# A decoder layer on eight cores: the input's four quarters issued by ScalarE instead of SyncE

## Chip, cores and metric

The kernel runs on 8 cores of one Trainium2 chip, one program on all of them, each core with its own data. The metric is the device time of the slowest core in microseconds.

## What is computed

One layer (DEPTH is 1) of a decoder trunk on 512 tokens of width 1024, in float32: a native sparse attention mixer, then a gated MLP with a causal convolution of width 3, each behind an RMSNorm and with a residual, then a last RMSNorm. Cut to what matters:

```python
for i in range(DEPTH):
    h = rmsnorm(x, attn_norm[i])
    x = x + nsa_mixer(h, nsa_w_in[j], nsa_cmp_pos[j], nsa_cmp_w1[j], nsa_cmp_w2[j], nsa_w_out[j])
    x = x + conv_glu_mlp(rmsnorm(x, mlp_norm[i]), mlp_w_up[i], mlp_conv_w[i], mlp_conv_b[i], mlp_w_down[i])
return rmsnorm(x, final_norm)

def nsa_mixer(h, w_in, cmp_pos, cmp_w1, cmp_w2, w_out):
    q, kc, vc, ks, vs, kw, vw, gate_logit = jnp.split(h @ w_in, splits, axis=-1)
    k_cmp = compress(kc, cmp_pos[0], cmp_w1[0], cmp_w2[0])
    v_cmp = compress(vc, cmp_pos[1], cmp_w1[1], cmp_w2[1])
    ...
    return o @ w_out
```

`rmsnorm(x, g)` is x * rsqrt(mean(x*x)) * g. The attention has three branches (compressed blocks, selected blocks, a window), mixed by sigmoid gates; with 512 tokens all 8 blocks are selected.

## The kernel before

Each core makes the output of 64 tokens. Keys and values need all earlier tokens, so each core loads the whole input window `xT` (128 partitions x 8 x 512, 2 MB) and projects it itself. All weights lie in HBM as 102 tiles of 128 x 1024 float32 (0.5 MB each), in the order of their use: 4 tiles for compressed keys and values (`N_KCVC`, tiles 0 to 3), 8 for queries, 4 for keys, 8 for the compression, 4 for values, 8 for the output, 44 for the MLP up, 22 down. They go through a ring of 10 slots (`slot_of`), which 14 more slots join once the split operands are done with.

Some tiles are "split": the product is made in three passes of a rounded format, with the weights as a high part `wh` and a low part `wl`, and the normed input as `hT_h` and `hT_l`. ScalarE makes the high parts (`high(i)`, L510) and the hT_h copies (L536, 8 of them, two for each quarter of the input); VectorE makes the low parts (`lows`, L660; hT_l, L673). TensorE's `project` (L898 to L900) makes 24 matmuls for each split tile, and for tile 0 it waits before each third one for the next hT_l. The norm's factor is applied behind the products, so that its sums (`sq`, L543) come later.

The order of the work at the start is set by each engine's program. On SyncE: tile 0, the four quarters of the input (`x_part`, each 128 rows of 4 KB, each with its own semaphore `x_in[i]`), tiles 1 to 9 without a wait, and from tile 10 on each tile behind a wait for the slot's last user. On ScalarE: the vectors (`vec`), a table load, the high part of tile 0, w_gate, the eight hT_h copies (each pair behind its quarter), the high part of tile 1, the tables `tab`, `w2k` and `w2v`, then the squares. ScalarE's transfers go through a DMA queue of their own, q10 in the profile; SyncE's are q1. Both queues are served by the core's 16 DMA engines.

Of the kernel before, what the change touches and what calls it, by code (L numbers as in the profile page):

```python
# [135 lines left out]
def slot_of(n):  # L136

    first_late = N_OUT + RING
    if n < first_late:
        return n % RING, n - RING if n >= RING else None  # L140
    if n < first_late + LATE:
        return RING + n - first_late, None
    return slot_of(n - RING - LATE)[0], n - RING - LATE
# [8 lines left out]
def split_index(n):  # L152

    return SPLIT.index(n)
# [9 lines left out]
def build(nc):  # L164
    x_d = nc.dram_tensor("xT", [P, KT, T], F32, kind="ExternalInput").ap()
# [11 lines left out]
    with ExitStack() as ctx:  # L177
# [8 lines left out]
        def at(off, name, shape, dt=F32):  # L186
            assert off + size(shape) <= nc.sbuf_usable_end, (name, off)
            return nc.alloc_sbuf_tensor_at(name, shape, dt, offset=off)
# [6 lines left out]
        def sem(name):  # L195
            return ctx.enter_context(nc.semaphore(name))
# [26 lines left out]
        xT = at(off, "xT_s", [P, KT, T])  # L223
# [42 lines left out]
        x_in = [sem(f"x_in{i}") for i in range(4)]  # L266
# [42 lines left out]
        def wait_low(eng, i):  # L309

            eng.wait_ge(dve_low, i + 1)

        def wait_used(eng, n):

            if n in SPLIT:
                eng.wait_ge(split_used, split_index(n) + 1)
            else:
                eng.wait_ge(whole, WHOLE.index(n) + 1)
# [48 lines left out]

        @block.sync
        def _(sp):
            def x_part(i):  # L370
                sp.dma_start(xT[:, 2 * i:2 * i + 2, :], x_d[:, 2 * i:2 * i + 2, :]).then_inc(x_in[i], 16)

            for n in range(N_END):
                s, before = slot_of(n)
                if n == 1:

                    for i in range(4):
                        x_part(i)
                if before in SPLIT:

                    wait_low(sp, split_index(before))
                elif before is not None:
                    wait_used(sp, before)
                elif s == RING:

                    wait_used(sp, N_V + 3)
                sp.dma_start(slots[s][:, :], w_d[n]).then_inc(slot_in[s], 16)
                if n == N_V:
                    sp.dma_start(x1[:, :], xq_d).then_inc(own_in, 16)
                    sp.dma_start(x1h[:, :], xh_d).then_inc(own_in, 16)  # L390
                if n == N_DOWN:

                    sp.wait_ge(o_ready, PAIRS)
                    sp.dma_start(fgain[:, :], fg_d).then_inc(fgain_in, 16)
            sp.wait_ge(out_done, 1)
            sp.dma_start(out_d, result[:, :]).then_inc(stored, 16)
            sp.wait_ge(stored, 16)
# [99 lines left out]
        def _(act):  # L497
            a = nc.scalar
            a.dma_start(vec[:, :], vec_d).then_inc(vec_in, 16)

            act.wait_ge(const_ready, 1)
            a.activation(table_first[:, :], ones[:, 0:1], ACT.Copy)
# [764 lines left out]
```

## Time and profile before

| | |
|---|---|
| time, median of 3 runs (lowest to highest) | 261.17 us (261.17 to 261.75) |
| the profiled execution's own time | 259.81 us |
| its span on the slowest core, core 7 | 258.0 us |
| spans of the eight cores | 256.7 to 258.0 us |
| busy: TensorE, VectorE, ScalarE, GpSimd | 92%, 39%, 26%, 22% |
| DMA | 57.92 MB, mean 224 GB/s over the span |

The span runs from the first to the last instruction on a core; the execution's own time holds what lies around it too. Busy shares are means over the whole span. A DMA issue stands on the queue of its engine (SPq, ACTq) with the time that the issue took; when its data landed is told apart from that. In the views, L and a number is a line of the kernel; in the changed kernel lines behind the change have smaller numbers.

### The profile page before, as it was taken

To read this page: it belongs to the slowest core of one execution; us is meant where nothing else is said; L and a number is where in the kernel's file an instruction comes from. 1 tells how busy PE (TensorE), PEld (TensorE's weight loads), DVE (VectorE), ACT (ScalarE), POOL (GpSimd) and SP (SyncE) were. 2 spreads that over 40 slices of the span, in tenths; PEclk is the share of its full clock that TensorE was granted. 3 is DMA by queue.
4 is the path that set the end of the run, shared out by engine and by line. 5 is a ranking of instruction groups with operands and counts; after the bars stand their busy time and mean duration, and the time that the engine had idled before them with its cause. 6 is when DMAs were issued, how large, how long until landed. Compare 5 with 4: busy or idle time off the path is not lost.

```text
span 258.0 us, 3615 instructions; the slowest of 8 cores (256.7 to 258.0 us)
## 1 busy us (share of the span) xinstructions
PE 237.5 (92%) x1429; PEld 125.9 (49%) x1429; DVE 99.6 (39%) x248; ACT 68.4 (26%) x131; POOL 56.5 (22%) x111
## 2 busy tenths in 40 slices
PE   0199999999999999999999998899999999999991
PEld 0177872278889975645886421222322323243330
DVE  3486538303451545694333101200526161648002
ACT  3478014065210214654244100101021212122001
POOL 3010060004960002256700000010505050534000
PEclk9999999999999999999999999999999999999997
DMA  6999954996203897020005999999999999999301
GB/s 143 289 362 343 332 184 128 305 311 215 83 4 90 272 270 265 0 84 0 0 0 166 331 314 337 335 346 348 324 297 331 339 346 342 337 317 316 133 0 41
DMA packets 16576, 57.92 MB, mean 224 GB/s; under 512 B 1840, under 2 KB 2480, under 8 KB 16560
## 3 DMA queue, kind: packets, MB, share of 16 engines
q1 hardware_dynamic: 15840, 56.50, 67.3%
q10 hardware_dynamic: 720, 1.20, 1.7%
q8 instruction: 11, 0.18, 0.3%
q14 instruction: 5, 0.04, 0.1%
HBM read 57.43 MB, written 0.26 MB: 224 GB/s over the span
## 4 chain that ended last, share of the span: by engine, by line
PE 58%; issue 21%; POOL 7%; DMA 5%; DVE 5%; ACT 2%; SPq 1%; POOLq 0%; DVEq 0%
POOL conv L469 7%; PE bank L1071 7%; PE bank L909 6%; PE bank L994 6%; PE bank L898 5%; DMA xT_s<-xT 5%; PE bank L899 5%; PE bank L900 5%; PE bank L1138 4%; PE bank L911 4%; PE bank L1089 3%; PE bank L1011 3%; PE bank L973 3%; PE bank L1145 2%; DVE prob L732 2%
## 5 line engine op out<-in xcount | busy, mean ns | idle before, releaser
L1138 PE MATMUL bank<-slot,hT 128*64 128x512 f32 (+1 forms) x192 | 43.1, 569 | 0.6 <-DVE hT L827 0.6
L898 PE MATMUL bank<-hT_h,wh 128*128 128x512 f32 x64 | 26.3, 411 | 12.4 <-DVE hT_l L673 12.1
L469 POOL TENSOR_SCALAR conv<-uT,vec 128x64 f32<-128x64 f32 x44 | 18.6, 439 | 48.5 <-ACT uT L517 48.5
L900 PE MATMUL bank<-hT_l,wh 128*128 128x512 f32 x64 | 25.7, 401 | 0.0
L899 PE MATMUL bank<-hT_h,wl 128*128 128x512 f32 x64 | 25.7, 401 | 0.0
L1138 PEld LDWEIGHTS bank<-slot,hT 128*64 128x64 f32 x192 | 11.6, 136 | 27.1 <-issue 25.7
L855 DVE SCALAR_TENSOR_TENSOR conv<-uT,vec,conv 128x64 f32<-128x64 f32 x88 | 21.1, 282 | 8.8 <-POOL conv L469 3.7
L1145 PE MATMUL bank<-slot,hT2h 128*32 128x512 f32 (+1 forms) x192 | 23.9, 569 | 0.0
L510 ACT ACTIVATE wh<-slot 128x1024 fp32r<-128x1024 f32 x12 | 12.7, 1055 | 37.6 <-DMA slot<-weights 27.7
L660 DVE TENSOR_TENSOR wl<-slot,wh 128x1024 fp32r<-128x1024 f32 x12 | 16.4, 1370 | 14.6 <-ACT wh L510 14.6
L898 PEld LDWEIGHTS bank<-hT_h,wh 128*128 128x128 f32 x64 | 12.5, 196 | 15.4 <-issue 12.1
L1162 PE MATMUL bank<-slot,aT 128*64 128x512 f32 x88 | 19.3, 594 | 0.0
L452 POOL TENSOR_TENSOR blk<-c,vec 128x256 f32<-128x256 f32 x16 | 13.4, 881 | 24.5 <-PE bank L947 24.5
L425 POOL TENSOR_TENSOR rstd_tok<-meansq,half_pow 128x6 f32<-128x6 f32 (+2 forms) x3 | 2.6, 872 | 72.3 <-DVE meansq L833 42.0
L522 ACT ACTIVATE prob<-prob,mn 128x512 f32<-128x512 f32 (+1 forms) x17 | 12.2, 717 | 11.6 <-DVE mn L732 11.6
L994 PEld LDWEIGHTS bank<-blk,slot 128*128 128x128 f32 x128 | 14.4, 192 | 0.1
L994 PE MATMUL bank<-blk,slot 128*128 128x128 f32 x128 | 14.5, 275 | 0.0
L436 POOL TENSOR_SCALAR bias<-tab 128x512 f32<-128x512 f32 (+1 forms) x9 | 6.5, 738 | 34.9 <-DVE mn L732 34.9
L1071 PE MATMUL bank<-wh,hT_h 128*128 128x512 f32 x32 | 14.1, 441 | 0.0
L900 PEld LDWEIGHTS bank<-hT_l,wh 128*128 128x128 f32 x64 | 12.5, 195 | 2.7
L899 PEld LDWEIGHTS bank<-hT_h,wl 128*128 128x128 f32 x64 | 12.5, 196 | 2.5
L732 DVE CUSTOM_DVE_ANT_0 prob<-bank,bias 128x512 f32<-128x512 f32 (+1 forms) x17 | 11.1, 684 | 6.2 <-PE bank L973 4.1
(171 smaller groups left out, 291.6 us busy)
## 6 DMA issues: line engine op xcount, KB each, us to landing
slot<-weights SPq DMA_DIRECT2D x102, 512.0 KB, 12.5
xT_s<-xT SPq DMA_DIRECT2D x4, 512.0 KB, 10.8
tab<-positions ACTq DMA_DIRECT2D x1, 673.5 KB, 9.1
x<-x_own SPq DMA_DIRECT2D x1, 256.0 KB, 8.6
fgain<-final_gain SPq DMA_DIRECT2D x1, 256.0 KB, 11.8
out<-result SPq DMA_DIRECT2D x1, 256.0 KB, 2.1
wg<-w_gate ACTq DMA_DIRECT2D x1, 192.0 KB, 9.3
w2k<-w_k ACTq DMA_DIRECT2D x1, 128.0 KB, 10.7
```

Of the source, the lines that this page charges most:

```text
L469: g_.tensor_scalar(conv[:, c % 2, side, b, :], uT[:, c % 2, side, b, HALO:Q], vec[:, V_TAP + 2 * 2 * FT + m:V_TAP + 2 * 2 * FT + m + 1], v ...
L660: v_.tensor_tensor(wl[:, r, :], slots[slot_of(SPLIT[i])[0]][:, :], wh[:, r, :].bitcast(F32), ALU.subtract).then_inc(dve_low, 1)
L732: v_.tensor_tensor_reduce(prob[r, n, :], tr[n % 2][r, :], bias[r, i % BIASES, :], 1.0, 10 * MASKED, ALU.add, ALU.min, mn[r, n:n + 1]).then ...
L855: v_.scalar_tensor_tensor(conv[:, c % 2, side, b, :], uT[:, c % 2, side, b, tap:tap + OWN], gain(V_TAP + tap * 2 * FT + m), conv[:, c % 2, ...
L898: t_.matmul(dst[:, :], wh[:, s, c], hT_h[:, k, :], start=(k == 0), stop=False)
L899: t_.matmul(dst[:, :], wl[:, s, c], hT_h[:, k, :], start=False, stop=False)
L900: m = t_.matmul(dst[:, :], wh[:, s, c], hT_l[:, k, :], start=False, stop=(k == KT - 1))
L994: m = t_.matmul(bank[2 * c + h][:, 0:P], w, blk[:, c, m_, :, :].rearrange("p g n -> p (g n)"), start=(m_ == 0), stop=(m_ == CJ - 1))
L1071: m = t_.matmul(bank[t][:, :], h_[:, k, ts], w_[:, s, 512 * kk:512 * kk + 512], start=(k == 0 and h_ is hT_h and w_ is wh), stop=(k == KT ...
L1138: t_.matmul(bank[c % 2][OWN * z:OWN * z + OWN, 0:w], hT2[:, k, :], side(k, z), start=(k == 0), stop=(k == KT - 1))
L1145: m = t_.matmul(bank[2 + c % 2][r:r + HTOK, 0:w], hT2h[:, kk, :], side(kk, z), start=(kk < 2), stop=(kk >= KT - 2))
L1162: m = t_.matmul(sc[0][OWN * h:OWN * h + OWN, :], aT[:, f, :], slots[slot_of(N_DOWN + f)[0]][:, 512 * h:512 * h + 512], start=(f == 0), sto ...
```

## The change

The four quarters are issued by ScalarE, right behind the vectors and ahead of the table load. SyncE issues weight tiles alone; its first ten have no wait between them. All waits on `x_in` and all users of the input stay as they are.

```diff
         @block.sync
         def _(sp):
-            def x_part(i):
-                sp.dma_start(xT[:, 2 * i:2 * i + 2, :], x_d[:, 2 * i:2 * i + 2, :]).then_inc(x_in[i], 16)
-
             for n in range(N_END):
                 s, before = slot_of(n)
-                if n == 1:
-
-                    for i in range(4):
-                        x_part(i)
                 if before in SPLIT:
...
             a = nc.scalar
             a.dma_start(vec[:, :], vec_d).then_inc(vec_in, 16)
+            for i in range(4):
+                a.dma_start(xT[:, 2 * i:2 * i + 2, :], x_d[:, 2 * i:2 * i + 2, :]).then_inc(x_in[i], 16)
 
             act.wait_ge(const_ready, 1)
             a.activation(table_first[:, :], ones[:, 0:1], ACT.Copy)
```

The start of SyncE's program before; `slot_117` is the first slot of the ring, so the rows behind the branch are tile 0, the input, tiles 1 to 4:

```order
L368 UNCONDITIONAL_BRANCH
L387 DMA slot_117<-weights 128x1024
L371 DMA xT_s<-xT 128x1024 x4
L387 DMA slot_118<-weights 128x1024
L387 DMA slot_119<-weights 128x1024
L387 DMA slot_120<-weights 128x1024
L387 DMA slot_121<-weights 128x1024
```

The same place in the changed kernel:

```order
L368 UNCONDITIONAL_BRANCH
L380 DMA slot_117<-weights 128x1024
L380 DMA slot_118<-weights 128x1024
L380 DMA slot_119<-weights 128x1024
L380 DMA slot_120<-weights 128x1024
L380 DMA slot_121<-weights 128x1024
L380 DMA slot_122<-weights 128x1024
```

The input's row is gone from SyncE, and tile 1 follows tile 0. The start of ScalarE's program before:

```order
L499 DMA vec<-vectors 128x224
L502 ACT_TABLE_LOAD
L502 ACTIVATE table_first<-ones 128x1
L510 ACTIVATE wh<-slot_117 128x1024
L530 DMA wg<-w_gate 128x384
L536 ACTIVATE hT_h<-xT_s,vec 128x512 x8
L510 ACTIVATE wh<-slot_118 128x1024
```

And in the changed kernel:

```order
L492 DMA vec<-vectors 128x224
L494 DMA xT_s<-xT 128x1024 x4
L497 ACT_TABLE_LOAD
L497 ACTIVATE table_first<-ones 128x1
L505 ACTIVATE wh<-slot_117 128x1024
L525 DMA wg<-w_gate 128x384
L531 ACTIVATE hT_h<-xT_s,vec 128x512 x8
```

The four issues stand ahead of the table load and of w_gate's issue; nothing else on ScalarE changes its place.

## Rows read from the trace of the kernel before

**Rows 1.** Waits of TensorE: who waited for whom, us in total, times, longest.

```profile
PE bank L898 <- DVE hT_l L673: 12.1, 1, 12.1
PE bank L1166 <- ACT sq L647: 1.6, 1, 1.6
```

**Rows 2.** Windows: length, busy time by engine, clock, DMA share, GB/s; MLP, 190 to 235 us.

```profile
190.00:235.00 45.00, 45.00 (x292) 14.17 (x290) 19.31 (x78) 8.00 (x16) 13.39 (x32) 1.00 1.00 332
```

**Rows 3.** Waits of SyncE's queue, the longest in total.

```profile
SPq L387 <- PE bank L1145: 48.4, 22, 4.9
```

**Rows 4.** Chain that ended last, core 7, start: start us, us, what.

```profile
2.57 12.97 DMA xT_s<-xT
...
15.57 1.34 ACT hT_h L536 x2
16.91 0.99 ACT wh L510
...
17.92 2.07 DVE wl L660
```

**Rows 5.** The same chain on core 2, start.

```profile
3.34 13.08 DMA slot<-weights
...
16.45 1.07 ACT wh L510
```

**Rows 6.** Timeline, first 6 us: start us, us, engine, line, what [idle before, releaser].

```profile
0.72 0.40 ACTq L499 DMA_DIRECT2D vec<-vectors  x1
...
1.17 2.17 SPq L371 DMA_DIRECT2D xT_s<-xT  x4
...
3.38 26.15 SPq L387 DMA_DIRECT2D slot<-weights  x13
...
5.47 1.06 ACT L510 ACTIVATE wh<-slot 128x1024 fp32r<-128x1024 f32 x1 [2.82 <-DMA slot<-weights]
5.48 0.33 ACTq L530 DMA_DIRECT2D wg<-w_gate  x1
```

**Rows 7.** Tiles 3 and 4: issue in the timeline; below each, us to landing.

```profile
4.92 0.78 SPq L387 DMA_DIRECT2D slot<-weights  x1
...
slot<-weights SPq DMA_DIRECT2D x1, 512.0 KB, 14.6
...
5.75 0.76 SPq L387 DMA_DIRECT2D slot<-weights  x1
...
slot<-weights SPq DMA_DIRECT2D x1, 512.0 KB, 15.6
```

**Rows 8.** DMA queues: packets, MB, share; 20.9 to 24.5 us, then 2.6 to 4.9.

```profile
q10 hardware_dynamic: 126, 0.64, 54.6%
q1 hardware_dynamic: 140, 0.51, 43.4%
...
q1 hardware_dynamic: 140, 0.52, 65.8%
q10 hardware_dynamic: 135, 0.11, 31.0%
```

**Rows 9.** Windows, as rows 2, at the start; the last two figures are the DMA's.

```profile
5.45:10.28 4.83, 0.00 (x0) 0.00 (x0) 1.23 (x1) 1.06 (x1) 0.00 (x0) 1.00 0.87 227
10.28:15.54 5.26, 3.42 (x8) 2.81 (x9) 3.75 (x6) 3.93 (x6) 0.00 (x0) 1.00 1.01 358
...
19.49:21.38 1.89, 1.60 (x8) 1.13 (x7) 0.49 (x1) 1.89 (x4) 0.00 (x0) 1.00 1.04 367
```

**Rows 10.** Windows of the first projection; the first busy time and count are TensorE's.

```profile
12.10:16.09 3.99, 3.97 (x9) 3.16 (x10) 3.27 (x5) 2.72 (x5) 0.00 (x0) 1.00 1.02 396
16.09:19.58 3.49, 3.49 (x16) 2.69 (x14) 3.07 (x3) 2.88 (x6) 1.07 (x1) 1.00 0.97 325
```

**Rows 11.** DMA of the first 15.54 us, all queues.

```profile
DMA packets 1252, 3.85 MB, mean 248 GB/s; under 512 B 131, under 2 KB 387, under 8 KB 1252
```

**Rows 12.** DMA queues, 5.6 to 9.9 us, the only row for data.

```profile
q1 hardware_dynamic: 263, 0.96, 84.4%
```

## Prediction

> **What bounds the kernel now.** I read three views in this order. First the list of what TensorE waited for: it waited once for long, 12.1 us at the very start for hT_l (L673), and the next longest wait is 1.6 us at the very end [rows 1]. In between TensorE has no gap worth naming: 45.00 of 45 us busy in the stretch from 190 to 235 us, although the DMA engines are busy there with a share of 1.00 [rows 2]. Weight tiles are not late there: it is SyncE that waits, 48.4 us in 22 waits, for TensorE to free slots [rows 3]. So whatever moves TensorE's start moves the end by about as much, and nothing later can absorb it.
>
> Second, the chain that ended last, read from zero, says what makes the start. On core 7 it is the fourth quarter of the input, issued at 2.57 us and 12.97 us under way, until 15.54; then the last two hT_h copies from 15.57 (1.34 us), the high part of the second weight tile on ScalarE (1 us), its low part on VectorE from 17.92 (2.07 us), and then, at 20.0, the second projection [rows 4]. On core 2 the same chain goes through the second weight tile instead: it landed at 3.34 + 13.08 = 16.42 us, and its high part began at 16.45 [rows 5]. The high part `high(1)` thus has two conditions, which came in together: input quarter 3 plus 1.36 us of hT_h (16.9 on core 7), and weight tile 1 (16.4 on core 2).
>
> Third, the issues. SyncE hands over weight tile 0, then the four quarters in 2.17 us from 1.17, then tiles 1 to 13 from 3.38. ScalarE hands over the vectors at 0.72, and w_gate at 5.48 [rows 6]. Weight tile 3 was issued at 4.92 and took 14.6 us, so it landed at 19.5; tile 4, issued at 5.75, took 15.6 and landed at 21.4 [rows 7]. Before 19.5 us, then, these had landed: tiles 0 to 3, four quarters, the vectors and w_gate.
>
> **The change, part by part.**
>
> *Issue times.* The quarters leave SyncE and follow the vectors on ScalarE. Their issues cost SyncE 2.17 us for four [rows 6]; I price them the same on ScalarE. ScalarE's table load (L502) and its first high part come after them, but ScalarE sat idle for 2.82 us before that high part, waiting for tile 0 [rows 6]. 2.17 us fit in there; were they twice as long, 1.5 us would stick out, and hT_h waits for the first quarter much longer than that. Cost: 0. The quarters' own issue stays where it was, from about 1.15 us. Gain: 0. SyncE issues tile 1 some 2.2 us earlier; that one lands early and stops being a condition of `high(1)`, which by itself saves nothing on core 7, where the quarter is the later one.
>
> *Order of transport.* This is the term that decides. Before, the quarters stood ahead of tiles 1 to 9 in one queue (q1). Now they stand in q10, and q1 has up to ten tiles ready from the start, so the 16 DMA engines have rows of both queues to move. What they do then is in the trace: while the positions table was under way, from 20.9 to 24.5 us, q10 moved 126 packets and q1 140; while the vectors were, from 2.6 to 4.9 us, 135 and 140 [rows 8]. That is turn by turn, one row each, whatever the rows' size. Quarters and tiles both have 128 rows of 4 KB. So quarter k lands about when tile k+1 does, and the fourth quarter only after 4 quarters and 4 more tiles.
>
> In bytes: the fourth quarter is in after tile 0, the vectors (0.11 MB), 4 quarters and 4 tiles, 9 x 0.524 + 0.11 = 4.83 MB. The set that had landed at 19.5 us before was 8 x 0.524 + 0.11 + 0.20 (w_gate, which is now behind the quarters in q10) = 4.50 MB. The other 0.33 MB at the 367 GB/s of the stretch behind that [rows 9] take 0.9 us. Fourth quarter: 20.4 us in place of 15.5, **+4.9 us**. Then hT_h, high and low parts follow as before, since `high(1)` stands behind the hT_h copies in ScalarE's program, and the second projection starts near 24.9.
>
> The Trainium skill ("DMA: Bandwidth & Descriptors", Queues, rings and completion order) says that an engine drains a whole packet, typically 9 to 17 descriptors, from one queue before it goes to the next. By that a tile's or a quarter's share of 8 rows would go in one turn, the fourth quarter could be through before tile 4, and the loss would be one tile (0.524 MB, 1.4 us) less, +3.5. The rows above interleave more finely than that, 126 against 140 over 3.6 us, so I keep the row by row figure.
>
> *TensorE's pace.* The first 9 matmuls took 3.99 us (0.44 each), the next 16 took 3.49 us (0.22 each), granted clock 1.00 in both stretches [rows 10]; 1.00 is the 2.4 GHz level, so the slow start stands only in the spacing. With the quarters coming 3 to 5 us apart, the first projection runs in pieces, and TensorE may still be slow when the second begins. Bounds: 0, if the pieces (10 us at the slow pace) suffice, to 9 matmuls x 0.22 us = 2.0. I take 0: from the third quarter on there is work without a gap, and its first projection ends before the low part is ready.
>
> *What else moves.* w_gate, the positions and w2 are issued later by the same 5 us; their users on TensorE and GpSimd come later by as much. Tiles 5 to 13 move no sooner or later, as the bytes ahead of them are the same.
>
> Sum: +4.9 us. The profiled execution took 259.81 us (span 258.0), so it would become 264.7; it was 1.4 us under the median of the runs, 261.17, and from that I forecast **266.1 us**.
>
> **How far that can be off.** Downward: from 5.45 to 10.28 us the engines moved only 227 GB/s at a share of 0.87, against 358 from 10.28 to 15.54 [rows 9]. If rows of two queues beside each other fill that dip, 1.10 MB go in 3.1 us rather than 4.8: -1.8. Turns of whole packets: -1.4. Both: +1.7, 262.9. Upward: 126 against 140 for four quarters lets in half a tile more, +0.7; the slow pace, +2.0. Both: +7.6, 268.8.
>
> **Rivals.**
>
> *ScalarE's queue is served first (no change).* If q10 were served ahead of q1, the quarters would be in as early as before, 0.5 us earlier without w_gate among them; tile 1 would then follow 1.3 us later, as before, and be the condition of `high(1)`. 260.7 us, within the measurement. Against it: 135 to 140 and 126 to 140 [rows 8]. 6%.
>
> *Two queues move more (faster).* Place: the first 15 us. The fourth quarter must land before about 15.4 us, with 4.83 MB, from the first rows near 2 us: 360 GB/s from the first byte, and all 16 engines ending together. Before, 3.85 MB had moved by 15.54 [rows 11] for the 2.93 MB of tile 0, vectors, w_gate and quarters that had landed, since some engines run ahead of others. At the 367 GB/s of the best stretch the quarter would land at 15.2 us; at 10% more, 404, at 14.0 and, with hT_h behind it, the high part would begin at 15.3 in place of 16.9: -1.6, 259.6 us. For it: the dip. Against it: no stretch of rows 8 or 9 with two queues moves more than one with one. 5%.
>
> *ScalarE's transfers are held behind SyncE's backlog (much slower).* w_gate was issued at 5.48 us, and from 5.6 to 9.9 us every packet on the data queues was q1's, not one q10's [rows 6, 12]. So something ahead of the queues held it for 4.4 us while SyncE had seven transfers pending. If the quarters are caught likewise, the fourth ends up to 4.4 us later: +9.3, 270.5 us. It decides if q10 shows a gap behind the vectors. Against it: the vectors' rows started at once beside tile 0's, and ScalarE has handed over its last quarter by about 3 us, when SyncE has five or six tiles pending. The Trainium skill ("Perfetto Trace Analysis", DMA Instruction — HWDGE) says that one descriptor generator is shared by the two issuing engines and locked by one at a time, with a buffer that can fill. The trace agrees in the 4.4 us; the issue of w_gate itself took 0.33 us, so no lock shows there. 8%.
>
> **Numbers.** The half share has 81% and gives the forecast; 262.9 to 268.8 are its bounds, and the three rivals lie outside. I call 0.3%, 0.8 us, what a measurement here can tell from no change. Slower by over that: 81 + 8 = 89%; within: 6%; faster: 5%.
>
> **What the changed profile would show.** In the chain from zero: the fourth quarter, issued near 2.5 us by ScalarE, landing near 20.4, and no weight tile between it and the second projection. TensorE's first wait 12 us or so as before, and further waits of some 2 to 3 us each for hT_l (L668 now) before 24 us. In any stretch from 5 to 20 us about as many packets on q10 as on q1. Later stretches alike, moved by 5 us. Wrong it is if q10 has clearly more packets than q1 there, if the stretch before 10 us moves 350 GB/s, or if TensorE's later waits shrink by what the start lost.

## The result and the profile after

The changed kernel takes 268.13 us (median of 4 runs, 267.6 to 268.46) against 261.46 us (261.17 to 261.78), +6.7 us; the ratio of the runs is 1.0264, 95% interval 1.0243 to 1.0284. Forecast were +4.9 us, 266.1 us, and a range from 262.9 to 268.8. Slower it is, inside the range, by more than the forecast. All times here and below are of executions in which neither die was slowed; two of the version with w_gate late, 303.38 and 301.37 us with one die at a clock of 0.81 to 0.87, stand outside.

The chain that ended last, changed kernel, core 7, from zero (start us, us, what), answers to [rows 4]:

```profile
2.12 1.18 ACTq L494
3.33 18.88 DMA xT_s<-xT
22.23 0.34 ACT hT_h L531
22.60 0.80 ACTq L535
...
24.04 0.48 ACT wh L505
24.54 2.11 DVE wl L655
26.69 0.50 PE bank L893
27.19 0.23 PE bank L894
```

The fourth quarter is handed over at 3.33 us and lands at 22.21, 6.67 us later than the 15.54 before. hT_h, the high part and the low part follow as they did, and the second projection starts at 26.69, 6.7 us later. This core's span went from 258.0 to 264.7 us: again 6.7. From the second projection's start to the end it is 238.0 us in both, so the start's loss arrives at the end whole. No weight tile stands in the chain.

The two queues between 7 and 20 us (packets, MB, share), changed kernel, core 4, the slowest of the profiled execution, answer to [rows 8]:

```profile
q10 hardware_dynamic: 560, 1.96, 52.7%
q1 hardware_dynamic: 564, 2.04, 46.8%
```

Half and half to within 1%, with rows of one size. On this core tile 4 landed at 20.3 us and the fourth quarter at 21.9; on core 7 21.4 and 22.2. So the quarter came behind the fourth tile that went along with it. Counts and landings alone do not say how long a turn is: turns of eight rows would be half and half, too. The order of the packets in the trace does. The next packet of an engine starts 3 or 4 ns ahead of the recorded end of a row; where exactly one packet starts there, the queue had changed in 6902 of 6913 cases (eight cores, 7 to 20 us; behind the small packet that completes a transfer the start looked for is 5 to 6 ns later). At a wrong offset it changes in about half. So the turns are single rows. By the turns of whole packets that the Trainium skill states ("DMA: Bandwidth & Descriptors", Queues, rings and completion order) the quarter could have come ahead of the tile; the trace decides for single rows.

The windows of core 4, with the columns of [rows 2], show two things that the forecast had not:

```profile
10.28:15.54 5.26, 2.90 (x6) 1.84 (x6) 1.69 (x3) 1.82 (x4) 0.00 (x0) 1.00 0.99 291
15.54:19.49 3.95, 3.42 (x8) 2.67 (x9) 2.56 (x4) 1.64 (x3) 0.00 (x0) 1.00 1.02 295
...
26.00:32.00 6.00, 5.59 (x15) 4.41 (x16) 4.18 (x4) 4.29 (x7) 0.00 (x0) 0.56 0.97 329
```

The engines are busy (0.99, 1.02) but move 291 and 295 GB/s; before, core 7 moved 358 in the first of these and 367 in the stretch that I priced by [rows 9]. The cores differ much here. In the mean of all eight the first stretch is as before (315 GB/s for 314), and it is the second that is slower, 300 for 350. And TensorE's granted clock is 0.56 from 26 to 32 us: for most of the second projection it is at the lower of its two levels. The same core's chain shows it in the spacing of the matmuls, 0.43 us for core 7's 0.23:

```profile
3.26 18.66 DMA xT_s<-xT
...
24.27 2.10 DVE wl L655
26.41 0.80 PE bank L893
27.21 0.43 PE bank L894
27.63 0.43 PE bank L895
```

Its second projection started 0.3 us before core 7's, and its span is 2.0 us longer, 266.7. Ahead of the fall TensorE had waited: what it waited for on core 4 (us in total, times, longest) answers to [rows 1]:

```profile
PE bank L893 <- DVE hT_l L668: 15.3, 3, 11.5
PE bank L1161 <- ACT sq L642: 1.5, 1, 1.5
...
PE bank L893 <- DVE wl L655: 0.8, 1, 0.8
```

One wait of 12.1 us has become three of 15.3 together, the last of 2.1 us from 21.4 to 23.5.

### The profile page after: what moved, and what is told of

It reads as the page before. It is cut to its first block, busy times and chain, and to the rows that moved or that the text cites. A ratio compares the mean times of both kernels' runs of the same rounds, so it can differ in the third digit from the quotient of the medians.

```text
span 266.7 us, 3615 instructions; the slowest of 8 cores (263.6 to 266.7 us)
## 1 busy us (share of the span) xinstructions
PE 242.5 (91%) x1429; PEld 128.4 (48%) x1429; DVE 99.2 (37%) x248; ACT 68.2 (26%) x131; POOL 58.6 (22%) x111
## 4 chain that ended last, share of the span: by engine, by line
PE 57%; issue 20%; DMA 7%; POOL 7%; DVE 5%; ACTq 1%; ACT 1%; POOLq 0%; DVEq 0%
DMA xT_s<-xT 7%; POOL conv L462 7%; PE bank L1066 7%; PE bank L904 6%; PE bank L893 5%; PE bank L989 5%; PE bank L894 5%; PE bank L895 5%; PE bank L1133 4%; PE bank L906 3%; PE bank L1084 3%; PE bank L1006 3%; PE bank L968 2%; PE bank L1140 2%; DVE prob L727 1%
## 5 line engine op out<-in xcount | busy, mean ns | idle before, releaser
L893 PE MATMUL bank<-hT_h,wh 128*128 128x512 f32 x64 | 28.3, 442 | 16.1 <-DVE hT_l L668 15.3
L894 PE MATMUL bank<-hT_h,wl 128*128 128x512 f32 x64 | 27.6, 431 | 0.0
L895 PE MATMUL bank<-hT_l,wh 128*128 128x512 f32 x64 | 27.2, 425 | 0.0
L893 PEld LDWEIGHTS bank<-hT_h,wh 128*128 128x128 f32 x64 | 13.3, 208 | 21.1 <-issue 11.5
L505 ACT ACTIVATE wh<-slot 128x1024 fp32r<-128x1024 f32 x12 | 12.6, 1052 | 31.2 <-DMA slot<-weights 21.7
L655 DVE TENSOR_TENSOR wl<-slot,wh 128x1024 fp32r<-128x1024 f32 x12 | 16.0, 1338 | 12.3 <-ACT wh L505 12.1
L445 POOL TENSOR_TENSOR blk<-c,vec 128x256 f32<-128x256 f32 x16 | 14.4, 944 | 23.4 <-PE bank L942 23.4
L895 PEld LDWEIGHTS bank<-hT_l,wh 128*128 128x128 f32 x64 | 13.6, 212 | 3.1
L429 POOL TENSOR_SCALAR bias<-tab 128x512 f32<-128x512 f32 (+1 forms) x9 | 7.6, 858 | 33.9 <-DVE mn L727 33.9
L894 PEld LDWEIGHTS bank<-hT_h,wl 128*128 128x128 f32 x64 | 13.5, 210 | 2.5
L1066 PE MATMUL bank<-wh,hT_h 128*128 128x512 f32 x32 | 14.1, 441 | 0.0
L727 DVE CUSTOM_DVE_ANT_0 prob<-bank,bias 128x512 f32<-128x512 f32 (+1 forms) x17 | 11.1, 684 | 6.2 <-PE bank L968 4.1
## 6 DMA issues: line engine op xcount, KB each, us to landing
fgain<-final_gain SPq DMA_DIRECT2D x1, 256.0 KB, 13.9
```

Of the source, the lines that this page charges most:

```text
L655: v_.tensor_tensor(wl[:, r, :], slots[slot_of(SPLIT[i])[0]][:, :], wh[:, r, :].bitcast(F32), ALU.subtract).then_inc(dve_low, 1)
L893: t_.matmul(dst[:, :], wh[:, s, c], hT_h[:, k, :], start=(k == 0), stop=False)
L894: t_.matmul(dst[:, :], wl[:, s, c], hT_h[:, k, :], start=False, stop=False)
L895: m = t_.matmul(dst[:, :], wh[:, s, c], hT_l[:, k, :], start=False, stop=(k == KT - 1))
L1066: m = t_.matmul(bank[t][:, :], h_[:, k, ts], w_[:, s, 512 * kk:512 * kk + 512], start=(k == 0 and h_ is hT_h and w_ is wh), stop=(k == KT ...
```

## Experiments

The theory: the quarters lose what the tiles that move along with them take. Rivals: ScalarE's queue is slow or held by itself, or two queues slow each other; for the part over the forecast, the rows' layout in HBM; for the slowest core, the clock. Each ratio is to runs of the kernel before taken beside the experiment (medians 260.68 to 260.99 us) and estimated from all runs, so it is not quite the quotient of two medians. Landing times below, where no core is named, are means over the eight cores of one traced execution: the fourth quarter landed at 14.9 us before and at 21.8 in the changed kernel, tile 1 at 16.5 before.

**One queue, the changed kernel's order.**

```diff
-                if n == 1:
-
-                    for i in range(4):
-                        x_part(i)
+                if 2 <= n <= 5:
+                    x_part(n - 2)
```

(in the kernel before, with w_gate's issue moved behind `high(1)`.)

> All on SyncE's queue, in the order in which things landed in the changed kernel (tile 0, tile 1, quarter 0, tile 2, quarter 1, ... tile 4, quarter 3); w_gate is issued behind the second high part. Theory (order of transport alone: what lies ahead of the fourth quarter in bytes): the fourth quarter still lands at 21 to 21.8 us (4.83 MB ahead of it, only w_gate's 0.2 MB gone), time 267.0 to 267.9. Rival (two queues beside each other slow the transport, or ScalarE's issue holds the quarters): it lands at 20.4 or sooner, time 266.3 or less.

Measured: 268.32 us, 1.0299 of the kernel before (1.025 to 1.0347). The fourth quarter landed at 21.4 us (20.5 to 23.4). Chain, core 7:

```profile
6.96 15.04 DMA xT_s<-xT
...
24.35 2.10 DVE wl L658
26.49 0.50 PE bank L896
```

With ScalarE out of it and one queue alone, the whole loss is there (the time is even a little over the expected range; in the profiled execution cores 2 and 5 lost 2.3 us behind a fall of the clock). So it isn't the issuing engine and not the second queue: it is the order in which rows reach the engines.

**No tile ahead of the quarters.**

```diff
+                if n == 1:
+                    sp.wait_ge(x_in[1], 16)
```

(in the changed kernel's loop on SyncE.)

> The changed kernel, but SyncE waits for quarter 1 to have landed before it issues tile 1 and the rest. Theory (tiles that share the engines): quarters 0 and 1 go alone, the fourth lands at 15 to 16 us, second projection near 20 to 20.8, time 260.8 to 262.2. Rival (a transfer issued by ScalarE is slow by itself or is held): the fourth quarter still at 19 or later, time 265 or more.

Measured: 260.97 us, 1.0016 (0.9994 to 1.0038): the loss is gone, and ScalarE still issues the quarters. Chain, core 7:

```profile
1.64 9.63 DMA xT_s<-xT
11.29 6.91 DMA slot<-weights
18.22 1.07 ACT wh L507
19.32 1.24 DVE wl L657
20.60 0.50 PE bank L895
```

The fourth quarter landed at 13.9 us, earlier than expected and 1.1 us earlier than before; now tile 1, issued behind quarter 1 and landed at 18.2 on this core (16.4 in the mean), is the condition of the high part. What the one gains the other gives back. (Behind quarter 1 tile 1 does share the engines: 0.17 MB of it had moved when the fourth quarter landed.)

**Two tiles ahead.** The same wait, on quarter 3, ahead of tile 3 (`if n == 3: sp.wait_ge(x_in[3], 16)`).

> The changed kernel, but SyncE issues tiles 0 to 2 at once and waits for quarter 3 to have landed before tile 3. Theory (the loss grows with the bytes of tiles let in among the quarters): 3.79 MB ahead, between the two ends; fourth quarter at 17.3 to 18.3 us, time 263.4 to 264.8. Rival (any company at all costs the whole loss): 21 us or later, time 267 or more.

Measured: 263.31 us, 1.0101 (1.0068 to 1.0134), fourth quarter at 16.8 us (16.0 to 17.5). A little sooner and cheaper than expected, but between the ends as the theory has it: with no, two and four tiles among the quarters, the fourth lands at 13.9, 16.8 and 21.8 us, 1.5 us for each of the first two tiles and 2.5 for each of the next two. The next two look dearer because nothing holds back what follows them: when the fourth quarter landed, 3.14, 4.03 and 5.81 MB had moved in all, so in the changed kernel some engines had gone on to tiles behind the fourth. By the megabyte it is 3.3 and 2.8 us. The rival, by which any company costs the whole loss, falls.

**Contiguous quarters, order of before and of the change.** The quarters' 4 KB rows lie 16 KB apart in HBM; here the host lays each quarter out in one piece.

```diff
-    x_d = nc.dram_tensor("xT", [P, KT, T], F32, kind="ExternalInput").ap()
+    x_d = nc.dram_tensor("xT", [4, P, KT // 4, T], F32, kind="ExternalInput").ap()
...
-                sp.dma_start(xT[:, 2 * i:2 * i + 2, :], x_d[:, 2 * i:2 * i + 2, :]).then_inc(x_in[i], 16)
+                sp.dma_start(xT[:, 2 * i:2 * i + 2, :], x_d[i]).then_inc(x_in[i], 16)
```

(in the kernel before; the same for ScalarE's issue in the changed kernel.)

> The kernel before, with the input laid out in HBM so that each quarter is one contiguous 512 KB (before, its 4 KB rows lie 16 KB apart). Theory (rows 16 KB apart are what makes the transport dip at 5 to 8 and 10 to 13 us, and with it the quarters late): no stretch under 300 GB/s behind 6 us, fourth quarter near 13 us, time 1.5 to 2.5 us under the kernel before. Rival (the dips come from eight cores starting at once, whatever they read): fourth quarter at 14.2 to 15.6 as before, time within 0.8 us of the kernel before.

> The changed kernel with the same contiguous layout of the quarters. Theory (the 1.5 to 2 us by which the loss is larger than the half share alone gives come from the rows' pitch): fourth quarter at 19.5 to 20.5, time 1.5 to 2.5 us under the changed kernel, near 266. Rival (they come from the engines' running apart): fourth quarter at 21 to 22.5, time 267.3 to 269.

Measured in the order of before: 260.72 us, 0.9983 (0.9961 to 1.0005); fourth quarter at 14.0 us in place of 14.9, second low part done 1.0 us sooner in the mean, but no gain in the time that is clear of the noise. From 5.45 to 10.28 us 276 GB/s moved in the mean of the eight cores and from 10.28 to 15.54 308, against 262 and 314 before: the dips of the first 13 us are thus not, or not mainly, the rows' pitch. In the changed order: 266.81 us, 1.0216 (1.0173 to 1.026), against 1.0264 for the changed kernel; fourth quarter at 20.0 us (19.1 to 21.2). The landing is the theory's; the time lies between theory and rival, and the two intervals overlap, so the time alone does not decide. Window of its core 7:

```profile
15.54:19.49 3.95, 2.87 (x10) 1.96 (x10) 2.22 (x4) 1.37 (x3) 0.00 (x0) 1.00 1.01 330
```

The same stretch in the changed kernel, core 7:

```profile
15.54:19.49 3.95, 2.51 (x6) 1.83 (x7) 2.23 (x4) 2.55 (x4) 0.00 (x0) 1.00 1.00 296
```

330 GB/s for 296, and in the mean of the eight cores 331 for 300 (six cores more, cores 5 and 6 less: 325 and 303 for 344 and 347). With contiguous rows the fourth quarter lands near where the forecast had it, 20.4, and 1.8 us sooner than without. But the order of before gains 1.0 us of landing as well, so with contiguous rows on both sides the change still costs 6.0 us of landing (6.9 without) and 6.1 us of time (266.81 against 260.72).

**TensorE kept busy in the gaps.** Extra matmuls in the first projection, into a bank that nothing reads; they add work. `again(n)` issues n of them, and k counts the eight steps of the projection, each of which waits for its hT_l.

```diff
+                        if k in (2, 6):
+                            again(4 if k == 2 else 8)
                         pe.wait_ge(hT_done, k + 1)
```

> The changed kernel with extra matmuls on TensorE while it waits for hT_l in the first projection (4 ahead of its third k, 8 ahead of its seventh; they write a bank that nothing reads). Theory (on the slowest cores the granted clock falls in the second projection after the gap and costs about 2 us): no core under 0.99 between 26 and 32 us, time 266.0 to 266.8. Rival (the cores differ by when their quarters land, and the clock costs nothing): within 0.8 us of the changed kernel, 267.4 to 268.9.

Measured: 267.73 us, 1.0257 (1.022 to 1.0293): the time settles nothing. Of the early falls, which cores 0, 3 and 4 had in the changed kernel's trace, there was one left, on core 7, where the eight matmuls were through 2.1 us before the next hT_l. With 18 in place of 8:

> The changed kernel with 4 extra matmuls ahead of the third k and 18 (in place of 8) ahead of the seventh, so that TensorE's gap before the last quarter is filled on cores where it lands late, too. Theory (the early fall of the granted clock, in the second projection, follows that gap): no core has a stretch at half the granted clock between 18 and 40 us, the sums' matmul starts 11.1 us behind the second low part on all eight; time 266.2 to 267.2. Rival (the fall comes whatever TensorE does in the gap): one or two cores at 12 to 13.4 us behind the low part, as in the changed kernel, time 267.6 to 268.9.

Measured: 268.70 us, 1.0299 (1.0266 to 1.0333). Windows of core 5, its slowest:

```profile
18.00:26.00 8.00, 7.77 (x32) 5.97 (x31) 4.53 (x5) 5.36 (x9) 1.07 (x1) 1.00 1.01 333
26.00:32.00 6.00, 6.00 (x28) 4.99 (x27) 4.17 (x4) 4.33 (x7) 0.00 (x0) 1.00 0.99 320
```

The half of the theory that speaks of the clock held: with the gap filled, it fell on no core between 18 and 40 us. The half that speaks of time did not: on four cores, where the fifth and sixth k came late, the 18 matmuls (4.26 us) lay on the path themselves, and the sums' matmul (the first to read `sq`, two projections on) came 12.5 to 12.6 us behind the low part on them, 11.1 on the others. That the fall follows the gap is also what the other traces show. In those of the changed kernel, of one queue, of contiguous quarters in the changed order and of these two, TensorE had a gap of 1.8 to 3.4 us in its first projection on ten of the 40 cores, and the clock fell in or behind it on eight of these ten; on the other 30 it did not fall there. A cure without a price was not found.

**For a better time.** Three versions of the kernel before. First, only w_gate's issue moved behind `high(1)`:

```diff
-            a.dma_start(wg[:, :, :], wg_d).then_inc(wg_in, 16)
             act.wait_ge(vec_in, 16)
...
             high(1)
+            a.dma_start(wg[:, :, :], wg_d).then_inc(wg_in, 16)
```

> The kernel before, with w_gate issued behind the second high part. Theory (whatever shares the engines before the quarters and tile 1 have landed costs its bytes): 0.2 MB less ahead of tile 1, which lands 0.5 us sooner, time 0.3 to 0.7 us under the kernel before. Rival (0.2 MB fits into gaps): within 0.3 us.

Measured: 260.17 us, 0.9972 (0.9951 to 0.9994), tile 1 at 15.6 us in place of 16.5, the fourth quarter at 14.1 in place of 14.9, the second low part done 0.9 us sooner: 0.2 MB out of the way are worth about 0.7 us of time (0.2 to 1.3 by the interval). Second, w_gate late, tile 1 ahead of the quarters and its two parts made ahead of the last two hT_h and hT_l:

```diff
-                if n == 1:
+                if n == 2:

                     for i in range(4):
                         x_part(i)
...
+                if k == 6:
+                    high(1)
...
+                if k == 6:
+                    lows(1)
```

> A version for a better time, one queue for both as before: SyncE issues tiles 0 and 1, then the quarters, then tile 2 and on; ScalarE makes the second high part, VectorE the second low part, ahead of the last two hT_h and hT_l; w_gate late. Theory (the fourth quarter and tile 1 bound the start; with the low part ready, only the first projection's last six matmuls stand behind the fourth quarter): fourth quarter at 15 to 16 us, second projection about 3 us behind it, near 18.3, time 1.2 to 2.2 us under the kernel before. Rival (TensorE is still at its slow pace then and gives it back): within 0.8 us of the kernel before.

Measured: 263.02 us, 1.0086 (1.0054 to 1.0118), slower. Chain, core 7:

```profile
1.61 10.71 DMA xT_s<-xT
12.41 0.73 ACT hT_h L537
13.26 0.76 DVE hT_l L676
14.16 0.77 PE bank L901
14.92 0.43 PE bank L902
15.35 0.43 PE bank L903
```

The rival is right and goes further: the bound is now the first quarter, which came 2 us later on this core (1.3 in the mean). TensorE starts at 14.16, its first ten matmuls take 0.43 us or more each and those from 19.26 on 0.23, so the first projection ends later than its last quarter asks. Third, contiguous quarters and late w_gate together:

> For a better time: the kernel before with contiguous quarters and w_gate behind the second high part, SyncE's order as before. Theory (both take bytes or time from what lies ahead of the fourth quarter and tile 1, and add up): fourth quarter near 13.3 us, tile 1 near 14.8, second low part done by 17.5 to 18.3 on the median core; time 1.0 to 2.0 us under the kernel before. Rival (with those early, the first projection bounds, or the clock's later falls hide it): 0 to 0.7 us under.

Measured: 260.20 us, 0.9969 (0.995 to 0.9988). Fourth quarter at 14.0, tile 1 at 15.5, each 0.7 us later than expected, and the second low part done about 1 us sooner in the mean than before; the time gains 0.7 us, as the rival has it. The two do not add up: late w_gate alone had brought the fourth quarter to 14.1 us and the low part 0.9 us forward, so contiguous rows give next to nothing on top of it. What the start gains is also lost again in part. The first projection bounds on four cores (the sums' matmul 11.4 to 11.9 us behind the low part there, not 11.1), and the windows of core 5 show the other part:

```profile
50.00:60.00 10.00, 10.00 (x59) 7.53 (x60) 0.00 (x0) 5.35 (x6) 0.00 (x0) 0.83 0.99 312
```

A granted clock of 0.83: from 54 us on TensorE is at its lower level for 3.4 us, and everything behind that is about 1.6 us later. Five of eight cores had that in this execution, none in the profiled one of before. Counted over cores and executions, the mean granted clock is 0.988 or less in 38 of 88 cases here, and in 24 of 120 in the runs of before beside them. TensorE is busy throughout the window, but not with the same work: right ahead of the fall, from 50.5 to 54.1 us, stand the 32 matmuls of w_gate's product, only 48 columns wide. In all twelve traces such a late fall begins between 0.6 us before the end of these matmuls and 0.2 us behind it, 27 times in 96 cores; on the other cores the same matmuls run without a fall behind them. This version beats both kernels, and by no more than late w_gate alone.

## Why the prediction held

*What bounds the kernel.* Right: the shift of the second projection's start, 6.7 us on core 7 and 6.9 in the mean of the second low part's end, is the shift of the span on core 7 (6.7), and no tile, slot or later wait took any of it up.

*Issue times, cost 0.* Right. Four issues took 2.86 us on core 4's ScalarE, the table load moved to 4.05, and ScalarE still waited 1 us for tile 0 ahead of its first high part. That tile 1 comes early saved nothing, as said.

*Order of transport, +4.9.* The mechanism is right and shown from both sides: the same order without ScalarE costs the same (one queue), and ScalarE's issue without the tiles' company costs nothing (no tile ahead). One of its supports does not carry: the packet counts of [rows 8], from which I took single rows and not turns of eight, would be as even with either. The choice was right, by the order of the packets above.

Its size was off by 1.8 us. The step that failed is the price of the last 0.33 MB and of what the engines run ahead: I took the landing time of tile 3 before and the 367 GB/s of the stretch behind it, in which no quarter was under way any more [rows 7, 9]. In the mean of the eight cores the same working gives 19.4 + 0.9 = 20.3 us, and the fourth quarter landed at 21.8. By 19.49 us 5.00 MB had moved, 0.23 less than before. And when the fourth quarter landed 5.81 MB had gone for a set of 4.83, 0.98 more; for tile 3 before it was 5.19 for 4.50, 0.69 more. The two differences, 0.23 and 0.29 MB, are 1.5 us at the 342 GB/s of that time. The rest of the miss is that I set the landing against core 7's 15.5 us, the latest before, where the mean is 14.9.

With contiguous quarters the two are gone (5.23 MB by 19.49 us, 5.42 at the landing, 0.59 more than the set), and the fourth lands at 20.0 us: the pitch of its rows accounts for the late landing. It does not account for all of the loss over the forecast, as the order of before gains by contiguous rows, too; with them the change costs 6.1 us, without 6.7, a difference within the noise. How the pitch does that inside the memory stays open; it wasn't tried.

*TensorE's pace, taken at 0, bound 2.0.* Wrong on the slowest core: core 4 lost 2.3 us in its second projection, core 0 1.3, the other six next to nothing. I had thought of a slow start that lasts, and named it as a bound; what happened is a fall after the 2.1 us gap (3.1 us on core 0), which the third quarter's work should have closed and did not, because the fourth came 5 us behind the third. Core 3 had a fall as well, from 22.8 to 26.2 us, over as its second projection began, at no cost. In each of the four runs the slowest core stood 1.0 to 2.0 us above the fifth of the eight, counted from the shortest. The kernel before has a slowest core like that, too: in 10 of 13 of its runs some core has a mean granted clock of 0.988 or less, and in nine of these it is the slowest, though not in the profiled one; so the two nearly cancel in the ratio, and +6.7 us is about what transport alone did (6.9 us in the mean end of the second low part).

*Rivals.* ScalarE's queue first: no, 560 to 564. Two queues move more: no. From 5.45 to 10.28 us core 4 moved 338 GB/s and core 7 321, against core 7's 227 before, but the mean of the eight cores is 253 against 262; the dip that I read on core 7 falls at another time on other cores. ScalarE held behind SyncE: no, q10 paused for 0.7 us at most behind the vectors. What held w_gate for 4.4 us in the kernel before stays open.

## What to carry to other kernels

Handing the critical input to another engine's DMA queue does not put it ahead: rows of two queues take turns, so every byte that the other queue has ready beside it is a byte ahead of it. Count what must land before the first wait is over, let only that into the engines first, on whichever queue, and hold back the rest, small loads that nobody needs yet included. And price the transport by the rate of a stretch that carries the same mix, not by that of the clean stream behind it.

## What the runs showed of the hardware

- Two queues that both had rows waiting took turns by single rows: the queue changed in 6902 of 6913 pairs of packets that follow each other on an engine.
- Rows of 4 KB that lie 16 KB apart, mixed with contiguous tiles: 300 GB/s in a stretch where the contiguous layout moves 331 (means of eight cores); the fourth quarter 1.8 us later in the changed order, 1.0 us in the order of before, and there nothing more with w_gate out of the way (14.1 and 14.0 us).
- TensorE's granted clock fell to its lower level (2.4 to 1.2 GHz) for 6.8 us on two of eight cores and for 3.4 us on a third, each time during or behind a gap of 2.1 to 3.1 us in its work. It also fell for 3.4 us at some point between 52 and 62 us on some cores of several kernels, where TensorE was busy (10.00 of 10 us in the window shown), each time at the end of 3.65 us of matmuls 48 columns wide. Why on 27 of 96 cores and not on the others stays open. An earlier start alone is not what makes it more frequent: contiguous quarters alone have a core at 0.988 or less in 21 of 88 cases, the kernel before beside them in 49 of 168.
